# Moving the index stage, the key picks and five attention heads in an eight-core encoder block

## The chip, the cores and the metric

One program runs on all eight cores of a Trainium2 chip. The time is that of the slowest core, in microseconds (us) on the device, and a kernel is told by the median of its runs. Every core computes the 64 output rows of its own block and recomputes whatever of the earlier sequence it needs; there is no exchange between cores. Each core's engines (TensorE for products, VectorE, ScalarE, GpSimd, called POOL in the trace, and SyncE, which issues most DMAs) each execute their own list of instructions strictly in the order written, and wait for one another through semaphores.

## What is computed

One layer of a hybrid encoder block, in float32. Both mixers read the same projection of the normalised input; T is 528 (16 meta tokens and 512 tokens), the width 1024.

```python
p = h @ w_in                                         # (528, 2248)
# A: attention over picked keys
c_q, c_kv, k_idx_raw, w_idx = split(p[:, :456], [256, 128, 64, 8])
c_q = rms_norm(c_q); q = c_q @ w_uq; q_idx = c_q @ w_iq
k, v = heads(rms_norm(c_kv) @ w_ukv)
k_idx = layer_norm(k_idx_raw)
score = sum_h relu(q_idx_h . k_idx) * w_idx_h        # 8 index heads
sel = top_k(visible(score), 132)
ya = softmax(q . k[sel] * scale - slope * dist) @ v[sel]   # 8 heads
# B: RWKV-7 time mixing, 8 heads of 64, over p[:, 456:] shifted by a token
w = exp(-exp(...tanh(wd) @ w_decay_up...)); a = sigmoid(a0 + ad @ w_aaa_up)
kk = k * k_k / norm(k * k_k)
S_t = S_(t-1) * w_t + (S_(t-1) @ -kk_t) (kk_t a_t) + v_t k_t ; y_t = S_t r_t
yb = (group_norm(y) + bonus) * g
h = layer_norm(alpha * h + concat(ya, yb) @ w_out)
h = layer_norm(alpha * h + conv_ffn(h))              # width 2816, 3 taps
```

## The kernel before

The middle of the kernel, from the first projection to the last value product, is one list of steps, MIXERS, built by hand in `mixers()` (L168). Every engine walks this list and executes, for each step, the part that a table `mine` assigns to it (TensorE's at the end of its block, ScalarE's, VectorE's and POOL's likewise). So the list is at the same time the queue order of four engines: a step moved in it is moved in each of them. The tools in it: `merged(a, b)` interleaves two lists in proportion to hand-given weights (WEIGHT, L141).

The names of the steps:

- `p x` projects a column tile x of w_in (k0 to k3, v0 to v3, wa, ki, kv) for all 528 rows: 48 matmuls, in three products of a high and a low part each. ScalarE makes the high part of the weights, VectorE or POOL (POOL_UNITS) the low part (L499). `due(job)` (L242) says up to which weight unit the parts are made at a step, so that some stand ahead of later work in the queues.
- `pw` is the product for the core's own window rows (68 rows) with the columns of r, the query rank and the gate: eight row blocks (units) of weights, not split; `pwT` transposes it. Weight units go through a ring of four buffers (RAW), and the load of a unit waits until the one four before it is used.
- Index stage: `kmean`, `kvar` (layer norm of the index keys, `index_keys` L1266 on VectorE), `ssq` (query norm), `widx`, `qi`, `ix 0..7` (index products and their weighted sum into SC), `top 0..16` (17 rounds of MAX8 and MATCH_REPLACE on VectorE, L1303 and L1306, that take out the best keys).
- Keys and values: `sskv` (value norm, with a 3.4 us reciprocal, L1283), `qp`, `kp`, `vp`.
- RWKV: `sq`, `th`, `ss` (key norms, with a reciprocal on VectorE), `a`, `z`, `scan`, `pow` (decays), `kn` and `ft` (the four feature steps, L1314 to L1334), `rd`, `ba 0..4` (products inside the chunks of pair p).
- The inversion: the 32x32 sub-blocks are sent to memory and loaded back with one block a partition (L606 to L623), a small meta block is inverted on POOL (`inv0`), then 30 columns on VectorE in ten pieces (`inv 0..9`, L1397 and L1399) and a share on POOL; the inverses go out and back the same way (L640, L644).
- Pairs of chunks p = 0..4: `tk` and `ka` (stage), `u0`, `nu`, `u` (solve: second blocks, from them, first blocks), `kx`, `qg`, `hy`, `zy` (turn: through the chunk and the state). `u0 1` is the first that needs the inverses.
- Attention heads: `S` logits, `E` exponentials, `V` sums, `T` transposes, `O` values.

In the kernel before the order is: k0 to k3, wa, ki, `ss`, decays, features with v0 and the window product among them, the v and kv projections with the index keys, `ix`, then the pairs 0 and 1 merged with `kp`, `vp` and the pieces of the inversion, then the picks, six at once and eleven merged with the pairs and all eight heads. After the list stand `ym`, the output product, and the conv-FFN.

Two resources tie the engines further. PSUM has four slots, taken by the steps in turn, so that a step waits until the step four before it in the list of slot users is evacuated. And SBUF is one arena whose views overlap: relu, wiq, kiT and qiT lay where the decays' Pp and key_sq lie, so index keys and the load of wiq waited for the last feature (`decayed`); Ti and Tp, the scratch of the inversion, lay in ptmp beside the logits buffers Lb and Pb.

## Time and profile before

| | us |
|---|---|
| median of 3 runs | 396.69 (396.33 to 398.82) |
| the profiled execution, its own time | 399.19 |
| its span on the slowest core, core 7 | 397.5 |
| spans of cores 0 to 7 | 390.5, 393.7, 394.1, 382.4, 382.7, 395.8, 388.0, 397.5 |
| their mean granted clocks | 0.870, 0.863, 0.863, 0.894, 0.888, 0.861, 0.864, 0.851 |

| engine, core 7 | busy us | share |
|---|---|---|
| TensorE matmuls | 327.9 | 83% |
| TensorE weight loads | 228.8 | 58% |
| VectorE | 208.3 | 52% |
| ScalarE | 126.0 | 32% |
| POOL | 82.3 | 21% |

The profile is of one execution. Its parts are used so: the windows view gives each engine's busy time in a stretch and the clock that TensorE was granted (1.00 is 2.4 GHz, 0.50 is 1.2 GHz); a timeline gives the instructions of one engine in order, with the idle time before them and what ended it in brackets; the chain that ended last follows the end of the kernel back through what released each step. Shares over the span are means of stages with different limits, so stages are read one by one. Times of a row are from the start of the span, in us.

### The profile page before, as it was taken

To read this page: it belongs to the slowest core of one execution; us is meant where nothing else is said; L and a number is where in the kernel's file an instruction comes from. 1 tells how busy PE (TensorE), PEld (TensorE's weight loads), DVE (VectorE), ACT (ScalarE), POOL (GpSimd) and SP (SyncE) were. 2 spreads that over 40 slices of the span, in tenths; PEclk is the share of its full clock that TensorE was granted. 3 is DMA by queue.
4 is the path that set the end of the run, shared out by engine and by line. 5 is a ranking of instruction groups with operands and counts; after the bars stand their busy time and mean duration, and the time that the engine had idled before them with its cause. 6 is when DMAs were issued, how large, how long until landed. Compare 5 with 4: busy or idle time off the path is not lost.

```text
span 397.5 us, 7465 instructions; the slowest of 8 cores (382.4 to 397.5 us)
## 1 busy us (share of the span) xinstructions
PE 327.9 (83%) x3082; PEld 228.8 (58%) x3082; DVE 208.3 (52%) x368; ACT 126.0 (32%) x233; POOL 82.3 (21%) x150
## 2 busy tenths in 40 slices
PE   0139999997689998994369799999975899999991
PEld 0129999782189875852366688789732333334330
DVE  2989221499963399499989764332143103040303
ACT  1564435792143433532122345312200001211100
POOL 5779612013301188840000000000001000000000
PEclk9999989998969997799555699755599698999997
DMA  6952922003921500961793001995409589995001
GB/s 189 246 134 71 255 53 88 2 0 91 248 60 29 134 15 1 303 229 53 184 209 127 0 4 47 317 320 184 197 0 341 201 260 336 324 364 239 0 0 26
DMA packets 41237, 58.46 MB, mean 147 GB/s; under 512 B 13518, under 2 KB 27619, under 8 KB 41205
## 3 DMA queue, kind: packets, MB, share of 16 engines
q1 hardware_dynamic: 40565, 56.29, 45.9%
q10 hardware_dynamic: 640, 1.71, 1.6%
q8 instruction: 24, 0.39, 0.4%
q14 instruction: 8, 0.07, 0.1%
HBM read 56.13 MB, written 1.33 MB: 145 GB/s over the span
## 4 chain that ended last, share of the span: by engine, by line
PE 43%; issue 24%; DVE 19%; ACT 5%; DMA 4%; POOL 4%; POOLq 0%; DVEq 0%; SPq 0%
PE slot L1606 34%; PE slot L1726 3%; DVE SC L1306 3%; DVE m L1303 2%; DMA xin<-x_rows 2%; PE slot L1689 2%; PE slot L1812 2%; DVE Xi L1399 2%; POOL h_tok L751 2%; DVE ptmp L1397 2%; DMA w_raw<-w_in 2%; POOL mv L740 1%; DVE TOK L1427 1%; DVE kiT L1273 1%; DVE tKv L1283 1%
## 5 line engine op out<-in xcount | busy, mean ns | idle before, releaser
L1606 PE MATMUL slot<-hT_hi,w_hi 128*128 128x264 f32 x176 | 53.0, 301 | 0.0
L1606 PE MATMUL slot<-hT_hi,w_lo 128*128 128x264 f32 x176 | 52.1, 296 | 0.0
L1606 PE MATMUL slot<-hT_lo,w_hi 128*128 128x264 f32 x176 | 52.1, 296 | 0.0
L871 POOL TENSOR_TENSOR row_rstd<-row_var,mhalf 128x2 f32<-128x2 f32 (+1 forms) x2 | 2.1, 1066 | 215.7 <-DVE row_var L1539 215.7
L1606 PEld LDWEIGHTS slot<-hT_hi,w_hi 128*128 128x128 f32 x176 | 35.6, 202 | 0.8 <-ACT csig L934 0.4
L1606 PEld LDWEIGHTS slot<-hT_lo,w_hi 128*128 128x128 f32 x176 | 35.6, 202 | 0.0
L1606 PEld LDWEIGHTS slot<-hT_hi,w_lo 128*128 128x128 f32 x176 | 35.5, 202 | 0.0
L1606 PE MATMUL slot<-TOK,N 32*32 32x64 f32 x352 | 21.5, 270 | 13.8 <-issue 10.1
L1639 PE MATMUL slot<-ident,h_tok 128*128 128x128 f32 (+1 forms) x32 | 7.2, 406 | 24.9 <-POOL h_tok L751 24.9
L1606 PEld LDWEIGHTS slot<-TOK,N 32*32 32x32 f32 x352 | 17.7, 141 | 15.1 <-issue 14.6
L499 DVE TENSOR_TENSOR w_lo<-w_raw,w_hi 128x1024 fp32r<-128x1024 f32 x9 | 12.5, 1386 | 19.2 <-ACT w_hi L896 19.0
L1571 DVE TENSOR_TENSOR tap_terms<-gbuf,parT 128x512 f32<-128x512 f32 (+1 forms) x6 | 3.6, 644 | 34.4 <-ACT gbuf L1152 34.4
L1639 PEld LDWEIGHTS slot<-ident,h_tok 128*128 128x128 f32 (+1 forms) x32 | 5.8, 224 | 25.9 <-issue 16.9
L1091 ACT ACTIVATE TOK<-slot 32x512 f32<-32x512 f32 x15 | 8.8, 588 | 34.1 <-PE slot L1606 34.1
L966 ACT ACTIVATE praw<-slot,parT 128x528 f32<-128x528 f32 x9 | 6.3, 701 | 34.5 <-PE slot L1606 27.4
L1726 PE MATMUL slot<-w_raw,h_win 128*68 128x512 f32 (+1 forms) x32 | 14.4, 603 | 2.9 <-DVE Aa L1322 2.0
L896 ACT ACTIVATE w_hi<-w_raw 128x1024 fp32r<-128x1024 f32 x11 | 11.6, 1051 | 16.0 <-DMA w_raw<-w_in 16.0
L814 POOL TENSOR_TENSOR Aa<-Aa,Pp 128x576 f32<-128x576 f32 x4 | 7.2, 1811 | 28.5 <-ACT Pp L1050 19.4
L1606 PE MATMUL slot<-diag,Pb 66*128 66x66 f32 (+2 forms) x80 | 12.7, 326 | 0.0
L1525 DVE SCALAR_TENSOR_TENSOR hx<-hx,slot 128x768 f32<-128x768 f32 (+1 forms) x2 | 1.6, 822 | 20.4 <-PE slot L1689 14.6
L1303 DVE MAX8 m<-SC 66x8 f32<-66x528 f32 x17 | 12.0, 706 | 0.5
L1159 ACT ACTIVATE g_rows<-slot 128x512 f32<-128x512 f32 (+1 forms) x3 | 1.7, 562 | 32.8 <-PE slot L1697 32.8
(359 smaller groups left out, 760.7 us busy)
## 6 DMA issues: line engine op xcount, KB each, us to landing
w_raw<-w_in SPq DMA_DIRECT2D x11, 512.0 KB, 5.9
raw_keys<-w_ffn_up SPq DMA_DIRECT2D x9, 512.0 KB, 9.0
raw_keys<-w_ffn_down SPq DMA_DIRECT2D x7, 512.0 KB, 10.2
raw_parts<-w_ffn_up SPq DMA_DIRECT2D x6, 384.0 KB, 9.6
w_raw<-w_in SPq DMA_DIRECT2D x8, 256.0 KB, 2.7
w_raw<-w_out SPq DMA_DIRECT2D x4, 512.0 KB, 6.9
raw_parts<-w_out SPq DMA_DIRECT2D x4, 512.0 KB, 11.9
raw_pair<-w_ffn_up SPq DMA_DIRECT2D x4, 512.0 KB, 15.2
```

Of the source, the lines that this page charges most:

```text
L499: eng.tensor_tensor(lo, raw_weights(u), hi, ALU.subtract).then_inc(s("low_pool" if u in POOL_UNITS else "low"), 1)
L751: pool.tensor_tensor(v, v, xin[0:ROWS[i], i, :], ALU.add).then_inc(s("normed"), 1)
L896: A(weight_parts(u)[0], raw_weights(u), ACT.Copy).then_inc(s("high"), 1)
L1091: last = A(of_all(rows, p, 1), by_head(job, rows), ACT.Copy)
L1303: then(V.max(best[:, 0, :], sc))
L1306: then(V.match_replace(sc, best[:, int(taken < 8), :], sc, TAKEN))
L1397: then(V.tensor_tensor(new, N3[:, j + 1:BLK, j:j + 1].to_broadcast([r, w, c]), X3[:, j:j + 1, 0:c].to_broadcast([r, w, c]), ALU.mult))
L1399: last = V.tensor_tensor(X3[:, j + 1:BLK, 0:c], X3[:, j + 1:BLK, 0:c], new, ALU.add)
L1606: last = pe.matmul(dst, a, b, start=n == 0, stop=n == len(pairs) - 1)
L1639: last = pe.transpose(slot(job)[:, P * k:P * k + r], token_rows(i)[:, P * k:P * (k + 1)], ident[0:r, 0:r])
L1689: last = pe.matmul(slot(job)[OWN * b:OWN * (b + 1), 0:m], a, raw_weights(u)[:, m * b:m * (b + 1)], start=u == FIRST[job], stop=u == LASTU[ ...
L1726: last = pe.matmul(slot(job)[0:WB, cols], h_win[:, k, :], w[:, cols], start=k == 0, stop=k == KT_D - 1)
```

## The change

The list of steps is put in another order, and what stood in the way in memory and in the load queue is moved with it:

- The projection of the index keys (ki) goes first, then the window product in three parts (two, three and three row blocks, WINDOW_UNITS) with kmean and kvar between them, pwT, ssq, widx, qi and the eight index products; the projections k0 and k1 are cut into halves (`ph` is the first half) between these.
- The picks follow: two each behind k2, k3 and wa, and the other eleven (BEFORE_NORMS) behind `ss`, in front of the decays, scans and features. kv is projected before `ss`.
- v0 to v3 stand among the feature steps; behind them ba, sskv, qp, kp, vp, and then the inversion, its pieces merged with the pairs 0 to 2 and with the heads up to `S 4`. The heads from `S 5` on are merged with the rest of the pairs.
- relu, wiq, kiT and qiT move to the end of the arena, Ti and Tp beside them; wiq is loaded by SyncE behind unit 10, the low-rank weights behind unit 12; SyncE's loads of residual, gains and raw_low come before the inverses, raw_inv after. POOL makes only the first low part. The sigmoid of the gate input is a step of its own (sg).

```diff
-EARLY_TOP = 6
+BEFORE_NORMS = ROUNDS - 6
 def mixers():
-    steps = projections("k0")
-    for j in range(NJ):
-        steps += projections(f"k{j + 1}" if j < NJ - 1 else "wa") + [("sq", j)]
-    steps += [("th",)] + projections("ki") + [("ss",)] + all_of("a")
+    steps = projections("ki") + [("pwa", 0), ("kmean",), ("pwa", 1), ("kvar",), ("pw",), ("pwT",), ("ph", "k0"), ("ssq",), ("widx",)]
+    steps += projections("k0") + [("sq", 0), ("qi",)] + all_of("ix", 5) + [("ph", "k1")] + all_of("ix", HEADS)[5:] + projections("k1")
+    tops = list(TOP)
...
+    for name, j in (("k2", 1), ("k3", 2), ("wa", 3)):
+        steps += projections(name) + [("sq", j)] + top(2)
+    steps += [("th",), ("sg",)] + projections("kv") + [("ss",)] + top(BEFORE_NORMS) + all_of("a")
     for j in range(NJ):
         steps += [("z", j), ("scan", j)]
-    steps += all_of("pow")
-    steps += [("kn", 0), ("kn", 1), ("ft", 0)] + projections("v0") + [("kn", 2), ("ft", 1), ("kn", 3), ("ft", 2)]
-    steps += [("pw",), ("ft", 3), ("pwT",), ("ba", 0), ("ba", 1)] + projections("v1") + [("rd",), ("ba", 2), ("ba", 3)]
-    steps += projections("kv") + [("ba", 4), ("kmean",), ("ssq",)] + projections("v2")
-    steps += [("kvar",), ("widx",), ("qi",), ("invb",), ("sskv",), ("inv0", 0)] + projections("v3") + [("inv0", 1)]
-    steps += all_of("ix", HEADS) + [("qp",)]
+    steps += all_of("pow") + [("kn", 0), ("kn", 1), ("ft", 0)] + projections("v0") + [("kn", 2), ("ft", 1), ("kn", 3)] + projections("v1")
+    steps += [("ft", 2)] + projections("v2") + [("ft", 3)] + projections("v3")
+    steps += all_of("ba", 2) + [("rd",)] + all_of("ba", 5)[2:] + [("sskv",), ("qp",)] + all_of("kp") + all_of("vp", 3) + [("invb",), ("inv0", 0), ("inv0", 1)]
     inversion = [("inv", n) for n in range(len(INV_PIECES))]
     first_pairs = stage(0) + stage(1) + solve(0) + turn(0) + stage(2) + [("bo",), ("br",)]
-    steps += merged(merged(first_pairs, all_of("kp") + all_of("vp", 3)), inversion)
+    heads = attention()
+    cut = heads.index(("S", 5))
+    steps += merged(first_pairs + heads[:cut], inversion)
...
-    return steps + TOP[:EARLY_TOP] + merged(rwkv, TOP[EARLY_TOP:] + attention())
+    return steps + merged(rwkv, heads[cut:])
...
-POOL_UNITS = [0, 2]
+POOL_UNITS = [0]
...
+WINDOW_UNITS = (range(0, 2), range(2, 5), range(5, KT_D))
...
-        relu, wiq, kiT, qiT = lay(end["Rw"], relu=(2, T), wiq=(2, 512), kiT=(T,), qiT=(NJ, WIN))
+        relu, wiq, kiT, qiT = lay(SIZE - 4440, relu=(2, T), wiq=(2, 512), kiT=(T,), qiT=(NJ, WIN))
...
-        Ti, Tp = ptmp[:, 0:256], ptmp[:, 256:512]
...
-                if u == 5:
+                if u == 10:
+                    sp.dma_start(wiq, w_iq[0].rearrange("(k p) n -> p k n", p=P)).then_inc(s("w_index"), 16)
+                if u == 12:
...
+            sp.wait_ge(s("index_sum"), HEADS)
             sp.wait_ge(s("normed_vector"), len(VECTOR_TILES))
...
-            load_units(RAW + RAW_PARTS + RAW_INV, RAW_LOW)
+            load_units(RAW + RAW_PARTS, RAW_LOW)
+            sp.wait_ge(s("inverted"), 1)
+            sp.wait_ge(s("inverted_pool"), 1)
...
-                act.wait_ge(s("decayed"), NJ)
-                act.dma_start(wiq, w_iq[0].rearrange("(k p) n -> p k n", p=P)).then_inc(s("w_index"), 16)
...
-                if kind == "pwT":
+                if kind == "pw":
                     low_parts(due("pw"))
```

The order of MIXERS that results, from `ss` to the start of the rest of the pairs (picks in front of the decays, logits between the pieces of the inversion):

```
ss top_6 .. top_16 a_0 .. a_3 z_0 scan_0 .. z_3 scan_3 pow_0 .. pow_3 kn_0 kn_1 ft_0 p_v0 kn_2 ft_1 kn_3 p_v1 ft_2 p_v2
ft_3 p_v3 ba_0 ba_1 rd ba_2 ba_3 ba_4 sskv qp kp_0 .. kp_3 vp_0 vp_1 vp_2 invb inv0_0 inv0_1 tk_0_0 inv_0 tk_0_1 ka_0
tk_1_0 tk_1_1 inv_1 ka_1 u_0 kx_0 inv_2 qg_0 inv_3 hy_0 zy_0 inv_4 tk_2_0 tk_2_1 ka_2 inv_5 bo br S_0 E_0 S_1 inv_6 V_0
E_1 S_2 V_1 inv_7 T_0 E_2 S_3 V_2 inv_8 T_1 O_0 E_3 S_4 inv_9 V_3 T_2 O_1 E_4 u0_1
```

## Rows read from the trace of the kernel before

**Rows 1.** The spans of the cores (span, mean granted clock of TensorE):

```profile
core 7: 397.5 us, clock 0.851
```

**Rows 2.** Busy time by stage, core 7 (stretch; engines; PEclk; DMA share, GB/s):

```profile
112.00:146.00 34.00, 33.95 (x369) 31.82 (x369) 18.08 (x27) 11.63 (x19) 8.51 (x20) 0.94 0.21 48
...
193.00:221.00 28.00, 20.38 (x312) 16.25 (x312) 26.00 (x53) 6.59 (x10) 0.00 (x0) 0.50 0.66 173
...
221.00:253.00 32.00, 30.83 (x592) 25.89 (x596) 19.62 (x41) 15.82 (x39) 0.00 (x0) 0.93 0.20 63
...
253.00:285.00 32.00, 32.00 (x396) 29.10 (x396) 8.32 (x24) 7.22 (x27) 0.00 (x0) 0.50 0.79 269
```

**Rows 3.** The same view of core 3, last stretch before the output product:

```profile
253.00:285.00 32.00, 27.03 (x344) 20.39 (x346) 10.92 (x27) 6.45 (x23) 0.00 (x0) 0.81 0.65 207
```

**Rows 4.** Chain that ended last in time order: the first six projections:

```profile
33.56 38.66 PE slot L1606 x288
```

**Rows 5.** Timeline, TensorE: window product and index queries:

```profile
91.56 12.80 PE L1726 MATMUL slot<-w_raw,h_win 128*68 128x512 f32 x28 [2.04 <-DVE Aa L1322]
...
137.14 2.00 PE L1606 MATMUL slot<-aQ,wiq 128*128 128x66 f32 x16
```

**Rows 6.** Timeline, TensorE: logits at half and full clock, transposes, values:

```profile
216.24 2.11 PE L1606 MATMUL slot<-kT,qT 64*66 64x512 f32 x4
...
231.00 1.15 PE L1606 MATMUL slot<-kT,qT 64*66 64x512 f32 x4
...
233.09 1.14 PE L1606 MATMUL slot<-diag,Pb 66*78 66x66 f32 x10
...
234.79 0.80 PE L1606 MATMUL slot<-PT,vtok 78*64 78x66 f32 x10
```

**Rows 7.** Timeline, VectorE: first and last instruction of the index keys:

```profile
137.19 0.70 DVE L1271 TENSOR_SCALAR relu<-slot 64x528 f32<-64x528 f32 x1 [2.98 <-PE slot L1606]
...
145.61 0.55 DVE L1279 TENSOR_SCALAR kiT<-kiT,parT 64x528 f32<-64x528 f32 x1
```

**Rows 8.** Timeline, TensorE then VectorE: ss, scans, first feature, low part behind features:

```profile
72.14 1.20 PE L1606 MATMUL slot<-key_sq,heads 128*32 128x288 f32 x16
...
80.14 5.18 DVE L1314 TENSOR_TENSOR_SCAN csig<-reset,csig 128x585 f32<-128x585 f32 x4 [1.04 <-ACT csig L934]
...
85.23 0.79 DVE L1322 SCALAR_TENSOR_TENSOR Aa<-KT,parT,slot 128x576 f32<-128x576 f32 x1
...
108.19 1.22 DVE L499 TENSOR_TENSOR w_lo<-w_raw,w_hi 128x1024 fp32r<-128x1024 f32 x1
```

**Rows 9.** Timeline, VectorE: two picks and the last pass (start, us, instruction):

```profile
187.85 0.71 DVE L1303 MAX8 m<-SC 66x8 f32<-66x528 f32 x1
...
189.39 0.71 DVE L1303 MAX8 m<-SC 66x8 f32<-66x528 f32 x1
...
219.54 0.70 DVE L1309 TENSOR_TENSOR SC<-SC,dist 66x528 f32<-66x528 f32 x1
```

**Rows 10.** Timeline and DMA views: sub-blocks out and back, first solve:

```profile
122.31 9.57 SPq L621 DMA_DIRECT2D blocks_in<-N  x8
...
135.32 0.34 SPq L623 DMA_DIRECT2D Ni<-blocks_in  x1
...
Ni<-blocks_in SPq DMA_DIRECT2D x1, 512.0 KB, 3.1
...
193.06 1.92 PE L1606 MATMUL slot<-TOK,N 32*32 32x64 f32 x32 [10.08 <-issue]
```

**Rows 11.** Timeline, VectorE: first and last instruction of the inversion:

```profile
157.26 0.24 DVE L1397 TENSOR_TENSOR ptmp<-Ni,Xi 128x30 f32<-128x30 f32 x1
...
185.24 0.17 DVE L1399 TENSOR_TENSOR Xi<-Xi,ptmp 128x9 f32<-128x9 f32 x1
```

**Rows 12.** Timeline, POOL: first and last instruction of its share:

```profile
138.58 0.39 POOL L843 COPY X<-N 8x256 f32<-8x256 f32 x1
...
174.48 0.23 POOL L830 TENSOR_TENSOR Xi<-Xi,ptmp 128x21 f32<-128x21 f32 x1
```

More of the change, by code:

```diff
@@ L668, in _ @@
             product(sp, "qp")
-            load_units(RAW + RAW_PARTS + RAW_INV, RAW_LOW)
+            load_units(RAW + RAW_PARTS, RAW_LOW)
+            sp.wait_ge(s("inverted"), 1)
+            sp.wait_ge(s("inverted_pool"), 1)
+            sp.dma_start(blocks_out.rearrange("n s t -> n (s t)"), Xi[0:NBLK, :]).then_inc(s("inverses_out"), 16)
+            sp.wait_ge(s("inverses_out"), 16)
+            for n, pairs in enumerate(SENT):
+                for q in range(4):
+                    sp.dma_start(blocks_at(q, pairs), blocks_of(blocks_out, q, pairs)).then_inc(s(f"inverses{n}"), 16)
+            load_units(RAW + RAW_PARTS + RAW_LOW, RAW_INV)
+            product(sp, f"z_{NJ - 1}")
+            sp.dma_start(wgate, w_gate_up[0]).then_inc(s("w_gate"), 16)
             for half in range(2):
@@ L1116, in without_state @@
                 empties(last, job)
-            mine = {"p": projected, "pw": window_rows, "pwT": window_queries, "ssq": query_roots, "sskv": value_roots, "kmean": key_squares, "kvar": key_roots,
+            mine = {"p": projected, "pw": window_rows, "pwT": window_queries, "sg": gate_inputs, "ssq": query_roots, "sskv": value_roots, "kmean": key_squares, "kvar": key_roots,
                     "widx": head_weights, "qi": index_queries, "qp": queries, "kp": keys, "vp": values_made,
@@ L1661, in lora, with first_half, projection_half @@
                 end_job(mm(slot(job)[:, 512:512 + T - EVEN], [(w, wad[rows, EVEN:T])]), job)
+            def first_half(name):
+                projection_half(f"p_{name}", 0)
             def projection(job, name):
+                for b in range(1 if ("ph", name) in MIXERS else 0, 2):
+                    last = projection_half(job, b)
+                end_job(last, job)
+            def projection_half(job, b):
+                if not b:
+                    begin(job)
                 u = FIRST[job]
@@ L1670, in projection @@
                 pairs = in_parts(pairs)
-                for b in range(2):
-                    if job == f"p_{PROJ[0]}":
-                        for i in ((0, 1, 2), (3, 4))[b]:
-                            evacuated(pe, f"hT{i}")
-                    last = mm(slot(job)[:, 512 * b:512 * b + HALF], [(w, v[:, HALF * b:HALF * (b + 1)]) for w, v in pairs])
-                end_job(last, job)
+                if job == f"p_{PROJ[0]}":
+                    for i in ((0, 1, 2), (3, 4))[b]:
+                        evacuated(pe, f"hT{i}")
+                return mm(slot(job)[:, 512 * b:512 * b + HALF], [(w, v[:, HALF * b:HALF * (b + 1)]) for w, v in pairs])
             def arrived_unit(u):
@@ L1728, in window @@
                         last.then_inc(s("units_used"), 1)
-                end_job(last, job)
+                return last
             def window_transposes(job):
@@ L1953, in _ @@
                 if kind in mine and step != FIRST_STATE:
-                    begin(name_of(step))
+                    if kind not in ("p", "pw"):
+                        begin(name_of(step))
                     mine[kind](name_of(step), *which)
+                if kind == "pwa":
+                    window_part_of(*which)
+                if kind == "ph":
+                    first_half(*which)
             begin("ym")
```

41 lines of the change are left out of this document (21 added, 20 removed).

## The prediction

> **What bounds the kernel now.** I read the spans first: core 7 sets the time [rows 1]. Then busy time by stage on that core [rows 2]. From 112 to 146 TensorE is busy 33.95 of 34 us and VectorE 18.1. From 193 to 221 it is the reverse: TensorE 20.4 of 28 at clock 0.50, VectorE 26.0. From 221 to 285 TensorE is full again, at 0.93 and then at 0.50; core 3, which ends at 382.4, had 0.81 in the last stretch [rows 3]. Then the chain that ended last: TensorE's six projections (33.6 to 72.2), ScalarE and VectorE through norms, scans and features, TensorE to 137, VectorE through index keys, index sums and inversion (to 185.4), the picks, then TensorE. So two queues alternate, each executed strictly in its written order, and the question is what each new order makes the other wait for.
>
> The sum is made on core 7, from the start of its span, against 397.5 (its execution took 399.2 beside a median of 396.7, so the difference is carried to the median).
> Small terms without a group are single rows of the same timelines: a table load of ScalarE 1.3, a mask 0.7, logits with their maximum 1.4, a head's sum 0.4, the norm of the values 3.4 and 0.8.
>
> **A: up to the key norms (step ss).** Six projections, ki, k0 to k3 and wa, are the same six as before: 38.7 us, 6.44 each, end 72.2 [rows 4]. New in front of ss on TensorE: kv 6.4; the window product, 12.8 for 28 of its 32 matmuls [rows 5], 14 in all, which before lay under the features; kmean, kvar, pwT, ssq, widx and qi, of which qi takes 2.0 [rows 5] and the others about 4 together; eight index products of the shape of a logits product, at most 1.15 [rows 6], taken as 1.0, 8; ss 1.2. Sum 35.6. One wait is added: projection k0 needs its low part, and VectorE makes it only after the index keys, queued since kvar. Those take 9.0 [rows 7], a square-root table load 1.3, the low part 1.2 [rows 8]: 11.5 after kvar, of which the last three window blocks cover 5.5 and pwT 1.0. That leaves 5, and a restart at half clock, 1.5. Without the cover of the window blocks it would be 11; without the wait 0. ss ends at 72.2 + 35.6 + 6.5 = 114.3, against 73.3 before.
>
> **B: norms, picks, scans, features, all on VectorE's queue.** ss ended at 73.3 and the reciprocal behind it at 79.1 (the scans start at 80.1 after 1.0 idle) [rows 8]: 5.8, so 120.1. The order then puts 11 of 17 picks in front of the first scan. A round takes 1.54 and the two closing passes 1.2 [rows 9]: 18.1, to 138.2. Only six rounds go under projections, where VectorE is idle (its 34-us stretch had 16 free [rows 2]); each pair sits behind the low part that waits for the projection two before, and there they cost nothing. Scans 5.2: 143.4. Features 22.9 (85.2 to 108.2) [rows 8] and two low parts now inside them, 2.4: 168.7. Meanwhile TensorE has a, z, kn_0, kn_1, v0 and kn_2: about 20 us from 114.3, so it is out of work near 135. kn_3 needs the PSUM slot that the first feature instruction empties, v1 that of the second (150.3), and three projections from there, 19.3 and 1.5 for half clock, end at 171.1. So TensorE stands some 15 us where before it ran a projection, and the two chains end within 3 us of each other. ba starts at 171.1; features before ended at 108.2.
>
> **C: blocks to the inversion.** Five ba products and their masks: 4.5, to 175.6. The sub-blocks go to memory and back: the last four issues start near 129.5, the load back is issued at 135.3 and takes 3.1 [rows 10], 9 us, so 184.6; before, this was under v2 and v3. Below it TensorE has qp, but kp waits for the value norm: product 1.1, table load 1.3, root 0.7, reciprocal and scaling 4.2, to 182.9; then kp, vp and the first pair's tokens, 12, make ka_0 ready at 194.7. VectorE does piece 0 of the inversion and then stands before ka_0.
>
> **D: inversion with five heads.** 30 columns spread over 157.3 to 185.4 are 20 us without what lies between [rows 11]; 18 remain after piece 0. Between them stand three ka masks 2.1, kx, qg and the first state 1.5, bo and br 1.7, five logits with maximum 7.0, three sums 1.1: 13.4. Short waits for u_0, kx_0 and hy_0 2. End 228.1. POOL's share starts with the meta block and ran 138.6 to 174.7 [rows 12], 36 us; from 175.5 it ends at 211.5, hidden with 16 to spare. SyncE's queue: the hx, gain and raw_low loads now stand ahead of the inverses; the last of them waits only for qp, kp and vp (192), 36 us early, nothing. Behind the inverses stand raw_inv and the gate weights, both wanted after 285. POOL's lost low part goes to VectorE inside A, where it is free; laying Ti and Tp elsewhere lets logits run during the inversion and costs nothing.
>
> **E: inverses back.** 185.4 to 193.1, 7.7 [rows 10, 11]: 235.8. The heads in front of it are used up by then, so TensorE stands as before and starts cold.
>
> **F: rest of the pairs and heads.** Before 193.1 to 285.0, 92. Gone are TensorE's waits beside the picks, 28 - 20.4 = 7.6 [rows 2]; five S, three T, two O: at full clock 1.15, 1.14, 0.80, and 1.83 times that at half [rows 6], so 10.8 or 19.8, middle 15. Less fill between a solve and its eviction (ScalarE 1.2, VectorE 1.4) exposes about one gap a pair, 4. That is 73: end 308.8. Bounds: TensorE's work there is 20.4/1.83 + 29.5 + 32/1.83 = 58 of full clock, less 10.8 is 47; all at full clock with 11 of waits 58, all at half 86 with 5 of waits 91. I take 73, nearest to the mixture that the rows show. The Trainium skill, "TensorE: Matmul & The Clock Gate", Part 1, has activity release the half-rate gate; the trace does not agree here, as TensorE counts as busy all of 253 to 285 and was granted 0.50. By that rule F would be 58 and the total 405; by the row 420.
>
> **G: from ym to the end.** 285.0 to 397.5, 112.5, unchanged: between the last token product and the end of the pairs lie some 31 us instead of 43, still room for the nine raw_keys loads, and the later rings are released by steps near the end in both. Up to 3 if not.
>
> **Sum.** 308.8 + 112.5 = 421.3, 23.8 above 397.5; 396.7 + 23.8 = 420.5, say 420.
>
> **Rivals.**
> 1. *Full clock in F.* Dense transposes bring TensorE to 2.4 GHz and it stays. For: 221 to 253 at 0.93, and core 3 at 0.81 afterwards [rows 2, 3]. Against: six of eight cores ran the end at half. 420 - 15 = 405.
> 2. *Half clock all through.* Starvation in D keeps TensorE at 1.2 GHz there too: S, T and O of five heads then take 20 and the other jobs 15, as long as VectorE's 33, so D grows by some 3, and F takes 91 (or 85 with one warm stretch). 420 + 18 = 438. For: 193 to 221 was at 0.50 with TensorE partly idle [rows 2].
> 3. *TensorE's queue alone sets the end (faster).* If VectorE's chain from norms to features fitted under TensorE's work, both long waits would go. TensorE from ss without the wait of A, 107.8: a, z, kn 10.3, four projections 25.8, ba 3.5, values 12.7, pairs 0 to 2 and bo, br 12.5, heads 10.8 = 183.4, inverses 7.7, F 73, G 112.5: 377. It decides where VectorE needs less than TensorE's 36 us between ss and ba; I count 5.8 + 18.1 + 5.2 + 25.3 = 54. For: before, VectorE was idle for 16 of 34 us, which is where the picks are meant to go. Against: the written order holds 11 rounds back behind ss.
> 4. *Smaller waits than I count* in A, C and D together, 10 to 15 less, F as taken: 407.
>
> **How the numbers follow.** Forecast 0.50 (412 to 430), rival 1 0.19, rival 2 0.13, rival 4 0.12, rival 3 0.06. The likeliest gives 420. The range 404 to 438 takes in the clock's two bounds and rival 4, and leaves out rival 3 and the far ends. One per cent, 4 us, is about what a measurement of this kernel can tell from no change. Rival 3 is faster; its half-way form, with some of the waits gone, could end within 1%: faster 0.05, within 1% 0.04, slower 0.91.
>
> **What the profile after would show.** ss ending near 114; VectorE unbroken from there to the last feature with eleven MAX8 pairs ahead of the scans; the last feature near 169 and the last v projection near 171; a wait of TensorE of some 15 us between kn_2 and v1 put down to the first features; blocks_in issues near 175, the write of the inverses near 228, the first second-block solve near 236, ym near 309, and the same 112 us behind it. The forecast is wrong if features end before 150, if the inversion ends before 205, or if F is under 60 at half clock.

## The result: 435.0 us, 9.6 per cent slower, and the profile after

| | before | after |
|---|---|---|
| median, us | 397.4 (396.3 to 398.8, 4 runs) | 435.0 (433.8 to 438.9, 4 runs) |
| ratio | 1 | 1.096, 95% interval 1.088 to 1.104 |
| profiled execution, its own time | 399.2 | 435.0 |
| its span, slowest core | 397.5 (core 7) | 433.0 (core 4) |

A run is counted, here and below, only where neither die ran slower than the other at a lower granted clock and its time is within 1.5% of the fastest of its kernel.

The prediction was 420, in a range of 404 to 438: the direction and the places were right, the size was 15 us short. The result lies above the 412 to 430 that the forecast itself named, and nearer to the 438 of rival 2 than to 420, though the mechanism of rival 2 did not come: F took 77 us, not 85 to 91. I read the profile after in the order of the prediction: stages first, then the steps at their borders.

Windows view of the kernel after, core 4 (stretch; busy time of TensorE, its weight loads, VectorE, ScalarE, POOL; granted clock; DMA share, GB/s), which answers [rows 2]:

```profile
77.40:85.40 8.00, 6.80 (x20) 2.48 (x20) 2.71 (x4) 2.92 (x5) 0.00 (x0) 0.57 0.08 18
85.40:93.40 8.00, 7.96 (x38) 6.04 (x39) 2.31 (x4) 1.38 (x3) 0.00 (x0) 0.79 0.00 0
...
120.00:150.00 30.00, 21.60 (x108) 16.42 (x96) 27.01 (x43) 15.53 (x34) 0.00 (x0) 0.78 0.00 1
...
200.00:237.00 37.00, 29.69 (x320) 22.45 (x319) 28.28 (x80) 13.31 (x28) 11.04 (x30) 0.70 0.85 213
237.00:245.00 8.00, 1.07 (x13) 0.91 (x13) 0.56 (x4) 1.20 (x5) 0.00 (x0) 0.50 0.49 117
245.00:272.00 27.00, 24.11 (x348) 19.86 (x344) 8.16 (x14) 6.39 (x15) 0.00 (x0) 0.50 0.22 74
272.00:297.00 25.00, 23.55 (x547) 20.96 (x549) 10.18 (x21) 11.77 (x25) 0.00 (x0) 0.91 0.19 56
297.00:322.00 25.00, 23.16 (x351) 22.03 (x344) 7.00 (x19) 5.82 (x18) 0.00 (x0) 0.50 0.96 333
```

From 120 to 150 VectorE is busy 27 of 30 us and TensorE stands for 8.4 of them: the picks in front of the features. From 245 to 322 the picks are gone, VectorE has two thirds of its time free, and TensorE is all but full, at 0.50 in two stretches of three.

Timeline of the kernel after, core 4, TensorE (start, us, instruction, idle time before it and what ended that):

```profile
77.41 6.80 PE L1615 MATMUL slot<-kiT,qiT 64*66 64x512 f32 x20 [2.35 <-ACT qiT L892]
...
119.57 1.20 PE L1615 MATMUL slot<-key_sq,heads 128*32 128x288 f32 x16
...
151.74 2.28 PE L1615 MATMUL slot<-Aa,headsT 32*128 32x288 f32 x4 [9.16 <-DVE Aa L1331]
...
159.28 0.59 PE L1615 MATMUL slot<-hT_hi,w_hi 128*128 128x264 f32 x1 [5.26 <-DVE Aa L1331]
...
179.06 2.67 PE L1615 MATMUL slot<-BT,Aa 64*64 64x64 f32 x144
```

The same of VectorE: the key norms, the first of the eleven rounds, the scans, the last feature, the inversion's first and last instruction, where in [rows 8, 11] the scans stood at 80.1 and the inversion went from 157.3 to 185.4:

```profile
123.81 3.75 DVE L1498 RECIPROCAL Aa<-Aa 128x576 f32<-128x576 f32 x1
127.48 0.65 DVE L1312 MAX8 m<-SC 66x8 f32<-66x528 f32 x1
...
145.80 5.18 DVE L1323 TENSOR_TENSOR_SCAN csig<-reset,csig 128x585 f32<-128x585 f32 x4
...
174.45 0.75 DVE L1343 TENSOR_TENSOR KT<-KT,csig 128x576 f32<-128x576 f32 x1
...
192.17 0.69 DVE L1393 COPY Xi<-Ni 128x1024 f32<-128x1024 f32 x1 [3.73 <-DMA Ni<-blocks_in]
...
237.11 0.17 DVE L1408 TENSOR_TENSOR Xi<-Xi,Ti 128x9 f32<-128x9 f32 x1
```

SyncE's queue and the end of the chain that ended last, which answer [rows 10]: the blocks out and back, the raw_low loads that now stand between, and TensorE's first solve behind them:

```profile
183.10 4.26 SPq L631 DMA_DIRECT2D blocks_in<-N  x8
188.90 0.34 SPq L633 DMA_DIRECT2D Ni<-blocks_in  x1
...
219.99 0.82 SPq L578 DMA_DIRECT2D raw_low<-w_ffn_up  x2
237.31 0.33 SPq L671 DMA_DIRECT2D blocks_out<-Xi  x1
240.21 4.39 SPq L675 DMA_DIRECT2D N<-blocks_out  x8
```

```profile
237.85 6.92 issue
244.78 5.82 PE slot L1615 x68
...
321.71 1.22 PE slot L1615 x2
322.93 5.98 PE slot L1706 x16
```

| border | predicted | after, core 4 | off by |
|---|---|---|---|
| ss ends (A) | 114.3 | 120.8 | +6.5 |
| last feature (B) | 168.7 | 175.2 | +6.5 |
| first ba (B) | 171.1 | 179.1 | +8.0 |
| Ni here (C) | 184.6 | 192.1 | +7.5 |
| inversion ends (D) | 228.1 | 237.3 | +9.2 |
| first solve (E) | 235.8 | 244.8 | +9.0 |
| ym (F) | 308.8 | 321.7 | +12.9 |
| end (G) | 421.3 | 433.0 | +11.7 |

The spans differ by 11.7. The other 3 us are the step from span to median: the profiled execution of before lay 2.5 above its median and that of after on it.

### The profile page after: what moved, and what is told of

Read it like the earlier page. It is cut to its first block, busy times and chain, and to the rows that moved or that the text cites. A ratio compares the mean times of both kernels' runs of the same rounds, so it can differ in the third digit from the quotient of the medians.

```text
span 433.0 us, 7478 instructions; the slowest of 8 cores (423.2 to 433.0 us)
## 1 busy us (share of the span) xinstructions
PE 340.9 (79%) x3082; PEld 238.8 (55%) x3082; DVE 205.6 (47%) x369; ACT 128.9 (30%) x235; POOL 71.6 (17%) x149
## 4 chain that ended last, share of the span: by engine, by line
PE 47%; issue 24%; DVE 17%; DMA 4%; POOL 3%; ACT 3%; POOLq 0%; DVEq 0%; SPq 0%; ACTq 0%
PE slot L1615 39%; PE slot L1706 3%; DMA xin<-x_rows 3%; PE slot L1751 2%; PE slot L1837 2%; DVE SC L1315 2%; DVE m L1312 2%; POOL h_tok L762 2%; DMA w_raw<-w_in 2%; DVE csig L1323 1%; DVE Xi L1408 1%; POOL mv L751 1%; DVE Ti L1406 1%; DVE Aa L1498 1%; DVE tKv L1292 1%
## 5 line engine op out<-in xcount | busy, mean ns | idle before, releaser
L1615 PE MATMUL slot<-hT_hi,w_hi 128*128 128x264 f32 x176 | 55.1, 313 | 6.5 <-DVE Aa L1331 5.3
L1615 PE MATMUL slot<-hT_lo,w_hi 128*128 128x264 f32 x176 | 53.9, 306 | 0.0
L1615 PEld LDWEIGHTS slot<-hT_hi,w_hi 128*128 128x128 f32 x176 | 37.3, 212 | 8.4 <-DVE Aa L1331 6.1
L1615 PEld LDWEIGHTS slot<-hT_hi,w_lo 128*128 128x128 f32 x176 | 37.2, 212 | 0.0
L507 DVE TENSOR_TENSOR w_lo<-w_raw,w_hi 128x1024 fp32r<-128x1024 f32 x10 | 13.1, 1320 | 11.9 <-ACT w_hi L907 11.7
L1615 PE MATMUL slot<-diag,Pb 66*128 66x66 f32 (+2 forms) x80 | 14.5, 358 | 4.4 <-DVE diag L1432 4.4
L1615 PEld LDWEIGHTS slot<-diag,Pb 66*128 66x128 f32 (+2 forms) x80 | 13.1, 264 | 4.9 <-issue 4.5
L1615 PE MATMUL slot<-kT,qT 64*66 64x512 f32 (+1 forms) x32 | 14.0, 569 | 1.8 <-DVE BONUS L1360 1.1
L1436 DVE TENSOR_TENSOR TOK<-TOK,slot 32x512 f32<-32x512 f32 (+2 forms) x12 | 8.2, 682 | 15.0 <-PE slot L1615 14.9
L816 POOL TENSOR_TENSOR KT<-KT,praw 128x528 f32<-128x528 f32 x4 | 4.9, 1222 | 62.6 <-ACT KT L978 62.6
L1303 DVE SCALAR_TENSOR_TENSOR SC<-relu,wix,SC 66x528 f32<-66x528 f32 x8 | 6.1, 765 | 15.9 <-ACT relu L892 15.9
## 6 DMA issues: line engine op xcount, KB each, us to landing
raw_pair<-w_ffn_up SPq DMA_DIRECT2D x4, 512.0 KB, 15.6
```

What stands on the lines that cost most here:

```text
L507: eng.tensor_tensor(lo, raw_weights(u), hi, ALU.subtract).then_inc(s("low_pool" if u in POOL_UNITS else "low"), 1)
L1436: return V.tensor_tensor(of_all(rows, p, q), of_all(rows, p, q), by_head(job, rows), ALU.add)
L1615: last = pe.matmul(dst, a, b, start=n == 0, stop=n == len(pairs) - 1)
```

## The experiments

Several measures are used. The time is that of the slowest core; in this kernel it moves by several us from run to run with the clock that one core or another is granted. So beside it stand the median span of a run's eight cores, and three medians over the cores of the profiled execution: the start of the first solve (the 32 solve products after the inverses), F from there to the output product (which starts 1.2 behind ym), and G from there to the end. The row of before spans its 27 counted runs beside all of the others.

The profiled execution of before is a long one: the median span of its cores is 392.1, where the 27 others have 384.1 to 390.4. Its cores that end at 388.0 or earlier have an F of 86 to 90 and a first solve at 186 to 188, the others 92 to 94 and 190 to 193. So a difference of F or of the first solve against before can be up to some 4 us off; those among the changed kernels do not have this doubt. Starts differ between executions too: ss has its median between 116.2 and 117.5 in all kernels below that share the front of the kernel after.

| kernel | counted runs, us | ratio to before (95%) | median core span, us | first solve | F | G |
|---|---|---|---|---|---|---|
| before | 394.6 to 399.0 | | 384.1 to 390.4 | 190.5 | 92.3 | 110.8 |
| after | 433.8 to 438.9 | 1.096 (1.088 to 1.104) | 426.3 to 428.1 | 241.8 | 76.8 | 108.3 |
| e1 ten rounds left out | 413.7 to 418.5 | 1.051 (1.043 to 1.058) | 409.9 to 410.5 | 223.7 | 76.8 | 108.5 |
| e2 eleven rounds behind the values | 424.8, 425.2 | 1.073 (1.065 to 1.081) | 419.0, 419.9 | 233.0 | 76.7 | 109.2 |
| e3 no heads in the inversion | 428.4, 431.7 | none | 419.5, 424.0 | 230.3 | 84.3 | 107.6 |
| e4 dense products before the solve | 429.1, 431.3, 433.0 | 1.088 (1.081 to 1.096) | 425.7 to 426.2 | 241.6 | 75.9 | 108.7 |
| e5 = e2 + e3 | 430.4, 431.8 | 1.086 (1.081 to 1.090) | 420.8, 423.5 | 218.8 | 84.6 | 108 or 123 |
| e6 index stage early in the old order | 401.0 to 405.5 | 1.012 (1.009 to 1.016) | 392.8 to 394.2 | 202.0 | 84.2 | 108.3 |
| e7 e6, all rounds in front | 400.7 to 404.4 | 1.015 (1.009 to 1.020) | 397.0 to 398.9 | 203.7 | 83.8 | 107.9 |
| e8 sq_0 behind the index products | 429.8 | none | 422.6 | 235.8 | 77.5 | 109.4 |
| e9 e6, inverses first | 396.7 | none | 392.5 | 193.2 | 91.7 | 107.7 |
| e10 e9, eight and nine rounds | 399.6 to 402.8 | 1.013 (1.008 to 1.018) | 390.2 to 395.4 | 193.2 | 90.9 | 107.8 |
| e11 e3, inverses first | 429.1, 431.9 | 1.085 (1.069 to 1.101) | 420.1, 420.5 | 227.7 | 84.4 | 108.1 |
| e12 e9, first heads behind the solve | 391.8, 397.0 | none | 388.2, 388.6 | 194.4 | 86.4 | 108.5 |

**e1, e2: what the eleven rounds cost.**

```diff
-TOP = [("top", k) for k in range(ROUNDS)]
+TOP = [("top", k) for k in range(6)] + [("top", ROUNDS - 1)]
...
-    steps += [("th",), ("sg",)] + projections("kv") + [("ss",)] + top(BEFORE_NORMS) + all_of("a")
+    steps += [("th",), ("sg",)] + projections("kv") + [("ss",)] + top(1) + all_of("a")
```

> The changed kernel without ten of the eleven rounds of picks that stand between the key norms and the scans (its output is then not the reference's; nothing else is left out). Theory 1, VectorE's queue between norms and features holds TensorE back: 10 rounds of 1.54 us go and TensorE can use nearly all of it, so -13 to -16 us, 435 to about 420. Theory 2, TensorE's projections set that stretch and VectorE's length is covered: 0 to -4 us.

Measured 416.3, 18.7 below the kernel after. Ten rounds are 15.4 us of VectorE [rows 9], the first solve comes 18.1 earlier, and nothing of it is given back in F or G. The step from ss to the scans is 15.4 shorter on every core, exactly the rounds themselves. Of the 2.7 beyond them, 1.3 is that ss already starts earlier in this execution (116.2 against 117.5 by the medians), in front of the edit. So all of the rounds lay on the path. e2 keeps them and moves them:

```diff
-    steps += [("th",), ("sg",)] + projections("kv") + [("ss",)] + top(BEFORE_NORMS) + all_of("a")
+    steps += [("th",), ("sg",)] + projections("kv") + [("ss",)] + all_of("a")
...
-    steps += all_of("ba", 2) + [("rd",)] + all_of("ba", 5)[2:] + [("sskv",), ("qp",)] + all_of("kp") + all_of("vp", 3) + [("invb",), ("inv0", 0), ("inv0", 1)]
+    steps += all_of("ba", 2) + [("rd",)] + all_of("ba", 5)[2:] + [("sskv",), ("qp",)] + all_of("kp") + all_of("vp", 3) + top(BEFORE_NORMS) + [("invb",), ("inv0", 0), ("inv0", 1)]
```

> The changed kernel with all its work, the eleven rounds moved from in front of the scans to behind the value products, in front of the inversion. Theory 1: 18 us go in front of the features, and come back only as far as VectorE had work there; it stood idle 3.7 us for the blocks and 7.2 us for ka_0, so about 11 are covered: -11 to -13 us, to about 423. Theory 2: no gain in front, and a loss behind, +0 to +7 us.

Measured 424.8 and 425.2, 10 below (the other four runs, not counted, 437.0 to 437.5). SyncE's queue of e2, core 1:

```profile
167.54 4.88 SPq L631 DMA_DIRECT2D blocks_in<-N  x8
...
229.31 0.33 SPq L671 DMA_DIRECT2D blocks_out<-Xi  x1
```

The blocks go out 15.6 earlier than on core 4 of the kernel after, but the inversion ends only 8.0 earlier, since the rounds now stand behind the blocks' return, in front of the first column. By the medians of the first solve they cost 18.1 in front of the features (241.8 against 223.7) and 9.3 behind the values (233.0 against 223.7), where the way of the blocks through memory covers a part.

**e3, e11, e5: what the heads between the pieces cost.**

```diff
-    cut = heads.index(("S", 5))
+    cut = 0
```

> The changed kernel with all eight heads behind the inversion, merged with the pairs as before. What the five heads cost in the inversion is VectorE's 8.2 us and waits on TensorE at half clock, some 10 us; behind it they cost 11 us of TensorE at full clock and 20 at half. Theory 1 (heads in the inversion are a small gain): +3 to +8 us. Rival (they only delay the inverses): -2 to -8 us.

Measured 428.4 and 431.7, some 5 below: the rival. SyncE's queue of e3, core 2, its slowest, shows that the gain was larger and partly lost:

```profile
219.06 0.33 SPq L671 DMA_DIRECT2D blocks_out<-Xi  x1
226.79 4.54 SPq L675 DMA_DIRECT2D N<-blocks_out  x8
```

The write goes out 18 us earlier than on core 4 of the kernel after, and takes 7.7 instead of 2.9 (by the medians over the cores 15.5 earlier, and 5.3 instead of 2.6): the gains, hx and raw_low loads, which SyncE issues ahead of it, are still under way. e11 is e3 with those loads behind the inverses:

```diff
+            sp.wait_ge(s("inverted"), 1)
...
+            load_units(RAW + RAW_PARTS, RAW_INV)
...
             sp.wait_ge(s("index_sum"), HEADS)
...
-            load_units(RAW + RAW_PARTS, RAW_LOW)
-            sp.wait_ge(s("inverted"), 1)
...
-            load_units(RAW + RAW_PARTS + RAW_LOW, RAW_INV)
+            load_units(RAW + RAW_PARTS + RAW_INV, RAW_LOW)
```

> e3 (the changed kernel, all heads behind the inversion) with SyncE's order of the kernel before, as in e9. In e3 the write of the inverses went out 18 us earlier than in the changed kernel and still came back only 13 earlier. Theory 1 (a head in front of the inversion costs VectorE's time there and is not given back behind it, and e3 hid half of that by the late write): 4 to 6 below e3's 428 to 432, so 423 to 427. Rival (what the heads cost in front they spare behind, where TensorE then has more work at half clock): no change against e3.

Inconclusive in its times, 429.1 and 431.9, no better than e3. In the traces the write takes 2.6 again, the first solve is at 227.7 against 230.3 and the output product at 312.7 against 317.2, so the slow write had hidden 2.6 at the first solve and up to 4.5 at the output product. Two cores of this execution then had a G of 123 and 124 instead of 108, at a clock of 0.79. Against the kernel after, five heads fewer in the inversion bring the first solve 14.1 forward and make F 7.5 longer: a head costs 2.8 us in front of the inverses and gives 1.5 back behind them.

> The changed kernel with both edits of e2 and e3: the eleven rounds behind the value products, and all heads behind the inversion. Theory 1 (two separate losses: rounds in front of the features hold TensorE, and heads between the pieces hold the inverses): the gains add up, 435 - 10 - 5 = 420. Rival (both gains are the same idle time of VectorE, so that the second only moves what the first has freed): no better than e2, 424 to 427.

Measured 430.4 and 431.8: by its time the rival or worse. By the traces the losses do add up: the first solve is at 218.8, 23.0 earlier than in the kernel after, where e2 has 8.8 and e11 14.1, and the output product starts at 303.4 against 318.6, 15.2 earlier (7.4 in e2 and 5.9 in e11). The write of the inverses takes 2.6 here, so e11 is the one to add. What follows is lost behind it. Windows view of e5 from the output product to the end, of core 6 and of core 2:

```profile
304.00:428.00 124.00, 108.16 (x604) 39.89 (x602) 26.40 (x53) 11.83 (x25) 2.13 (x2) 0.78 0.53 171
```

```profile
300.00:407.00 107.00, 90.41 (x604) 35.66 (x602) 26.42 (x53) 11.78 (x25) 2.13 (x2) 0.93 0.57 197
```

The same 604 matmuls, 124 us at clock 0.78 or 107 at 0.93; four cores had the one and four the other. From 332 to 400 the granted clock is 0.81 or 0.82 on cores 0, 1, 6 and 7, and 0.97 to 1.00 on the other four. So the time of e5 does not compare its order with the others. Had all cores had the 108, their spans would lie near 411, as those of the other four do (407.2 to 417.1). The second run of e5 also has four cores at a mean clock of 0.80 to 0.81, and cores 4 and 5 of e11 had a stretch of 92 us at 0.81. Why the low clock came in these, and in no core of the kernel after, stays open: no run here separates it.

**e4: is TensorE only cold for want of dense work?**

```diff
+WARM = 20
...
+                if p == 1:
+                    for _ in range(WARM):
+                        mm(slot(job)[:, 0:P], [(ident[:, :], blk[:, :])])
```

> The changed kernel with 20 extra products of 128x128 (constants, into the slot that the first solve overwrites) where TensorE waits 6.9 us for the inverses. Theory A, the last stretch is slow because TensorE enters it at half clock: it goes up to 2.4 GHz there and the stretch from the first solve to ym falls from 77 us by 8 to 15, total 420 to 427. Theory B, the small products themselves keep the granted clock at 0.50, whatever stood before: -3 to +3 us and the same clock in the windows after the first solve.

Timeline of e4, core 7, TensorE (the twenty products are two records each):

```profile
235.76 6.05 PE L1616 MATMUL slot<-blk,ident 128*128 128x128 f32 x40
243.12 1.08 PE L1616 MATMUL slot<-TOK,N 32*32 32x64 f32 x32 [1.30 <-DMA N<-blocks_out]
244.13 1.15 PE L1616 MATMUL slot<-kT,qT 64*66 64x512 f32 x4
245.58 1.92 PE L1616 MATMUL slot<-TOK,N 32*32 32x64 f32 x32 [0.30 <-ACT TOK L1102]
```

Measured 429.1 to 433.0 and F 75.9 instead of 76.8: theory B, against the 8 to 15 of theory A. The clock did rise: the first solve took 1.08 and the logits 1.15, the prices of full clock. The second solve took 1.92 again. So what follows, solves of 32x32 products with gaps behind them, did not hold the clock that dense products had brought up. The median of the runs, 431.3, is 3.7 below that of after; F accounts for 0.9 of that, and the rest is within what the slowest core moves from run to run.

**e8: why A came 6.5 late.**

```diff
-    steps += projections("k0") + [("sq", 0), ("qi",)] + all_of("ix", 5) + [("ph", "k1")] + all_of("ix", HEADS)[5:] + projections("k1")
+    steps += projections("k0") + [("qi",)] + all_of("ix", 5) + [("ph", "k1")] + all_of("ix", HEADS)[5:] + [("sq", 0)] + projections("k1")
```

> The changed kernel with one step moved: sq_0 (ScalarE's square of the shifted keys, which waits for POOL) stands behind the index products instead of in front of qi. Theory 1 (the 6.5 us by which ss came late against the sum are mostly the index products at half clock, 1.9 each instead of 1.0): the wait of 2.35 in front of ix_0 goes, nothing else, ss 0 to 2.5 earlier, 433 to 435. Rival (the lateness is ScalarE's queue: one late eviction starves TensorE and so keeps its clock down): the index products run at 0.9 to 1.0 each and ss is 5 or more earlier, 428 to 430.

Measured 429.8 in its one counted run, 5 below, with the other three at 436.9 to 438.0; the median core span is 422.6, against 426.3 to 428.1. This is the rival. ScalarE in the kernel after, core 4, the square of sq_0 and the eviction of qi behind it:

```profile
76.21 0.77 ACT L1049 ACTIVATE key_sq<-KT,parT 128x576 f32<-128x576 f32 x1 [1.48 <-POOL KT L816]
76.90 0.37 ACT L892 ACTIVATE qiT<-slot 128x264 f32<-128x264 f32 x1
```

Rows of e8, core 5: TensorE's index products and ss, and the windows that answer to 77.4 to 93.4 above:

```profile
74.00 4.08 PE L1615 MATMUL slot<-kiT,qiT 64*66 64x512 f32 x20 [0.57 <-ACT qiT L892]
...
112.00 1.20 PE L1615 MATMUL slot<-key_sq,heads 128*32 128x288 f32 x16
```

```profile
74.00:79.30 5.30, 4.08 (x20) 1.69 (x20) 2.73 (x4) 2.96 (x5) 0.56 (x1) 1.00 0.15 38
79.30:93.00 13.70, 13.66 (x97) 11.73 (x98) 6.52 (x8) 5.68 (x8) 1.12 (x1) 1.00 0.14 39
```

ScalarE's eviction of qi stood behind sq_0, which waits for POOL's shift. One wait of 2.35 instead of 0.57 in front of ix_0, and TensorE's clock was 0.57 for 8 us and 0.79 for the next 8, where it is 1.00 in e8. This is no matter of one core: in each of the eight cores of after, e1 to e5 and e11 the wait is 2.35 or 2.36 and the clock of the 8 us behind it 0.50 to 0.62, and in each of the eight cores of e8 the wait is 0.57 and the clock 0.90 to 1.00. Core 5 of e8 started its whole sequence 1.6 earlier than core 4 of the kernel after (pwT at 62.7 against 64.3), so of the 7.6 by which ss is earlier 6.0 belong to the moved step: 1.8 of waiting and some 4 of clock. The Trainium skill, "TensorE: Matmul & The Clock Gate", section "HAM oscillation", describes waits for a DMA between bursts, longer than the 2.35 us here, behind which the next burst starts at half rate. These traces agree in kind, and show it behind a shorter wait that is followed by sparse products.

**e6, e7: could the index stage be early at no cost?** The order of the kernel before, on the memory and the SyncE order of the kernel after, with the index stage behind pwT:

```diff
-    steps += [("pw",), ("ft", 3), ("pwT",), ("ba", 0), ("ba", 1)] + projections("v1") + [("rd",), ("ba", 2), ("ba", 3)]
-    steps += projections("kv") + [("ba", 4), ("kmean",), ("ssq",)] + projections("v2")
-    steps += [("kvar",), ("widx",), ("qi",), ("invb",), ("sskv",), ("inv0", 0)] + projections("v3") + [("inv0", 1)]
-    steps += all_of("ix", HEADS) + [("qp",)]
+    steps += [("pw",), ("ft", 3), ("pwT",), ("sg",), ("kmean",), ("ba", 0), ("ssq",), ("ba", 1), ("kvar",), ("widx",)]
+    steps += projections("v1") + [("qi",), ("rd",), ("ba", 2), ("ba", 3)] + all_of("ix", 4) + [("ba", 4)] + all_of("ix", HEADS)[4:]
+    steps += projections("kv") + TOP[:3] + [("sskv",)] + TOP[3:5] + projections("v2") + TOP[5:11]
+    steps += [("invb",), ("inv0", 0)] + projections("v3") + [("inv0", 1), ("qp",)]
...
+    steps += TOP[11:] + heads[:3]
-    return steps + TOP[:EARLY_TOP] + merged(rwkv, TOP[EARLY_TOP:] + attention())
+    return steps + merged(rwkv, heads[3:])
```

> The order of the kernel before, on the changed kernel's memory layout: index stage right behind pwT, eleven rounds under the projections kv, v2 and v3 and in front of invb, the last six rounds and the first logits in the wait for the inverses, the rest of the pairs merged with all the other heads. Theory 1 (what costs is rounds in front of the features; rounds under projections cost nothing): features and first ba as in the kernel before (features end near 108), first solve near 193 to 196, then 80 instead of 92 us to ym, since TensorE no longer stands beside the picks: 385 to 390 in all. Rival (the half clock fills what the picks leave, as the same TensorE work behind the inversion runs at 0.50): no change within 1 per cent, 393 to 400.

e7 has TOP[5:17] behind v2, and none behind the inversion.

> As e6, but all seventeen rounds in front of invb. Theory 1: six rounds, 9.2 us, more than the projections cover, so the inversion starts up to 9 later and the wait for the inverses is empty again: 0 to 9 above e6. Rival (TensorE's queue is the limit there and the rounds stay under it): equal to e6 within 1 us.

Measured 401.9 and, for e7, 400.7 to 404.4: neither is faster than before, and by their slowest cores they can't be told apart. F fell by 8 (92.3 to 84.2), and the first solve came 11.5 later, 13.2 in e7. SyncE's queue of e6, core 0, its slowest:

```profile
190.59 0.82 SPq L573 DMA_DIRECT2D raw_low<-w_ffn_up  x2
191.51 0.37 SPq L665 DMA_DIRECT2D blocks_out<-Xi  x1
204.49 4.05 SPq L669 DMA_DIRECT2D N<-blocks_out  x8
```

The write of the inverses took 13.0 us behind two 512 KB loads that had just been issued and the hx and gains loads in front of them, and 2.9 in the kernel after; over the cores of e6 it took 8.5 to 13.0. On this core e7 costs nothing more than e6: its inversion ends 7.5 later (199.0), the write takes 5.9, and the load back starts at 204.9 against 204.5. By the medians over the cores the later rounds do cost something: the write goes out 7.2 later and takes 3.9 instead of 9.8, the first solve is 1.7 later, and the median core span is 397.0 to 398.9 against 392.8 to 394.2. So theory 1 of e7 (0 to 9 above e6) is the better one there.

**e9, e10, e12: what is left when that is mended.**

e9 is e6 with the SyncE edit of e11.

> e6 with SyncE's loads in the order of the kernel before: the inverses go out first, residual, gains and the raw_low and raw_inv weights behind them. In e6 the write of the inverses was issued at 191.5 and the load back only at 204.5, 13 us instead of 2.6, with the other loads on the same queues. Theory 1 (those loads hold the write up): the load back is issued 3 us behind the write, the first solve comes near 198, and the time is 9 to 11 below e6, 391 to 394. Rival (TensorE's work behind the inversion then only runs at half clock for longer): within 4 of e6, 398 to 403.

e10 is e9 with:

```diff
-    steps += projections("kv") + TOP[:3] + [("sskv",)] + TOP[3:5] + projections("v2") + TOP[5:11]
-    steps += [("invb",), ("inv0", 0)] + projections("v3") + [("inv0", 1), ("qp",)]
+    steps += projections("kv") + [("inv0", 0)] + TOP[:3] + [("sskv",)] + TOP[3:5] + projections("v2") + TOP[5:8]
+    steps += [("invb",)] + projections("v3") + [("inv0", 1), ("qp",)]
...
-    steps += TOP[11:] + heads[:3]
+    steps += TOP[8:]
...
-    return steps + merged(rwkv, heads[3:])
+    return steps + merged(rwkv, heads)
```

> e9 with three rounds less in front of the inversion (eight there, nine in the wait for the inverses), POOL's meta block one projection earlier, and all heads merged with the rest of the pairs. Theory 1 (in e6 the inversion ended 6 late because of VectorE's rounds and of POOL's later start): the write of the inverses goes out near 186, the first solve comes near 194, the time is 3 to 5 below e9, 387 to 390. Rival (the nine rounds in the wait reach into the first solves and the heads begin later): equal to e9 or up to 3 above.

e12 is e9 with:

```diff
-    steps += TOP[11:] + heads[:3]
+    steps += TOP[11:]
...
-    return steps + merged(rwkv, heads[3:])
+    return steps + merged(rwkv, heads)
```

> e9 with one thing moved: S_0, E_0 and S_1 stand behind the first solve step instead of in front of it. In e9 ScalarE's eviction of the first solve waited behind the first exponential, which waits for VectorE's last six rounds, 7.4 us at 195.6. Theory 1 (every engine's queue holds what stands behind one late step): the second solve step starts near 197 instead of 203, the output product 5 to 6 earlier, 388 to 392, 1 to 2 per cent faster than the kernel before. Rival (the time saved is spent at half clock later): the second solve comes earlier but the output product starts within 2 us of e9's 286, 395 to 398.

e9 had one counted run, 396.7: 5 below e6, between the two expectations. The first solve is 8.8 earlier, and F 7.5 longer, which was expected by neither. Timeline of e9, core 7, SyncE, TensorE and ScalarE:

```profile
186.31 0.33 SPq L644 DMA_DIRECT2D blocks_out<-Xi  x1
188.98 4.02 SPq L648 DMA_DIRECT2D N<-blocks_out  x8
```

```profile
193.73 1.91 PE L1609 MATMUL slot<-TOK,N 32*32 32x64 f32 x32 [5.46 <-issue]
203.04 1.92 PE L1609 MATMUL slot<-TOK,N 32*32 32x64 f32 x32 [7.39 <-ACT TOK L1095]
```

```profile
200.85 0.73 ACT L1071 ACTIVATE Pb<-Lb,nmax 66x528 f32<-66x528 f32 x1 [18.68 <-DVE nmax L1419]
...
201.70 1.19 ACT L1095 ACTIVATE TOK<-slot 32x512 f32<-32x512 f32 x2
```

The first solve is ready at 195.6, and its eviction stands in ScalarE's queue behind the first exponential, which waits for VectorE's last six rounds. e10 moves the heads away from there but puts nine rounds in the wait, and the third solve waits 7.82 for VectorE instead: 399.6 to 402.8, the rival. e12 moves only the heads. Its two counted runs are 391.8 and 397.0 and the other four 398.6 to 399.8, against 395.2 to 399.0 of before beside them: not shown to be faster. Core 1 of it:

```profile
195.83 1.92 PE L1609 MATMUL slot<-TOK,N 32*32 32x64 f32 x32 [10.89 <-issue]
...
199.71 1.91 PE L1609 MATMUL slot<-TOK,N 32*32 32x64 f32 x32
204.90 1.92 PE L1609 MATMUL slot<-TOK,N 32*32 32x64 f32 x32 [3.27 <-DVE TOK L1430]
```

The 7.39 is gone, the median F falls from 91.7 to 86.4, and the median span of the eight cores from 392.5 in e9 to 388.2. That is no less than in the kernel before (384.1 to 390.4). On core 1, the slowest, F is 91.0 all the same, at clock 0.63 where the others had 0.68 to 0.73: the slowest core is the one that is granted least.

## Why the prediction was right, and where it was short

**What bounds it: right.** Two queues alternate, and each new order is paid in what it makes the other wait for. By the medians over the cores the first solve came 51.3 later than before (241.8 against 190.5), and F and G gave 18 back. Of the 51.3 ten of the eleven rounds are 17 to 18 (e1), the heads 14.1 (e11) and sq_0 6.0 (e8). The remaining 13 or 14 are a net figure: kv, window product and index stage now stand in front of ss, which comes 46.4 later, and the stretch from the first ba to the write of the inverses is 15 shorter than before, even with the heads in it. No run undid that alone.

**A: missed by 6.5.** The failed term is "eight index products of the shape of a logits product, at most 1.15, taken as 1.0, 8". The first five took 6.80 busy and 8.0 with their gaps, the last three 3.10, after a wait of 2.35 that the sum did not have. On ScalarE I had not asked what stands in front of qi's eviction; e8 shows that this alone was 6. The other wait of A has the size that the sum gave it, 5.38 for 5, by luck: it has another cause. The chain of the kernel after, core 4:

```profile
53.48 1.67 PE slot L1751 x4
...
55.16 7.12 DMA w_raw<-w_in
...
62.30 1.06 ACT w_hi L907
63.36 0.81 ACT win_rows L892
```

TensorE stood in front of pwT, since the eviction of the window rows is queued on ScalarE behind the high part of a weight unit whose load landed at 62.3. The low part behind the index keys, which the prediction blamed, was done at 64.6 and k0 began at 65.1: it would have ended only half a microsecond sooner.

**B: right as a sum.** Norms, rounds, scans and features took 54.4 from the end of ss to the last feature, for 54.4; within it the norms took 0.9 more and the features 1.1 less. TensorE stood 9.2 and 5.3, for "some 15". ba came 1.5 later than the sum. v1 waits for the second feature's first instruction, which a low part of 2.1 us holds back: it started at 159.3, 2.5 behind the sum's 150.3 and the 6.5 of A. The projections from there took 19.8, 1.0 less than the sum.

**C: right.** From the first ba to Ni 13.0 for 13.5; ka_0 7.4 behind the sum, as all before it.

**D: right in its terms, short by 1.8.** From ka_0 to the end of the inversion 35.2 for 33.4. What the heads cost there was 14.1 (e11 against after), where the sum had 8.1 of VectorE's time and a share of the 2 us of waits; so the other terms of D were some 3 too large and hid the error. POOL's share was no limit, as predicted.

**E: right.** 7.5 for 7.7. What I put at nothing, the loads that SyncE now issues ahead of the inverses, is indeed nothing in the kernel after, where raw_low is issued at 220, 17 us before the write. It becomes 5 us on the slowest core of e3 and 10 on that of e6 (2.7 and 7.2 by the medians), as soon as the inversion ends earlier. That cover I had priced as "36 us early, nothing", without saying what it costs when it is gone, and it was half as long: SyncE needs 16 us to issue the hx and gains loads alone (203.2 to 219.7).

**F: short by 4.** 77 for 73. Its terms can be read apart. TensorE's waits beside the picks, 7.6: e11, with all heads and no picks in F, has 84.4 against 92.3, 7.9, less whatever the profiled execution of before is too long there. The five heads, 15 less the 4 of exposed gaps, 11: e11 against after shows 7.5, and this is the term that failed. So the heads do not pay: 14.1 in front of the inverses for 7.5 behind them. I had taken work off F at a middle clock; that much of what the heads do there lies in the gaps of solves that stay is my reading, and no run shows it apart. Rival 1, full clock, did not come. There was one case less against it than I wrote: five of the eight cores of before ran the end at half, not six, since core 6 had 0.68. The Trainium skill, "TensorE: Matmul & The Clock Gate", Part 1, has activity release the half rate. This trace does not agree either: TensorE was busy 24.1 of 27 us from 245 and 23.2 of 25 from 297, both at 0.50.

**G: right.** 111.3 for 112.5.

**Rival 2, half clock all through (438),** is nearest to the result and still not what happened. F had its stretch at 0.91 and took 77, not 85 to 91, and D grew by 1.8, not by a half clock throughout: its clock was 0.70. The 11.7 by which the span exceeds the sum lie in A (6.5), F (3.9), D (1.7) and B (1.5), less 1.9 in C, E and G. **Rival 4, smaller waits,** had the sign wrong.

**Rival 3, faster,** asked VectorE's chain to fit under TensorE's 36 us; it took 54.4. e6 to e12 put the rounds where VectorE is less loaded and show why even that gives little. F of the kernel before held thirteen rounds (20 us of VectorE); e6 and e7 have none there, nor the first three steps of the heads, and F is 8 shorter at most. The solves there still run at half clock with gaps between them, and the first solve came 11.5 to 13.2 later, 3.9 in e12.

## What to carry to other kernels

When one list orders several engines, price a moved step on every queue that executes a part of it, DMA too: the costliest misses here were an eviction behind a step that waited for POOL, one behind an exponential, and a write behind two loads. Ask of each step that comes earlier what will then stand right in front of it, and how long each cover is, since a cover of 17 us in one order is gone in the next. And before work is moved away from an engine, look whether the stretch is short of that engine's time or of another's clock: of the 20 us of rounds taken out of F here, 8 counted at most.
